# Sample attention of the first group: key pages transposed, scores and values of eight samples in column strips on TensorE, one softmax

## The edit

- Key pages are stored transposed by the host (128 dimensions on partitions, 4 KB rows as before).
- Each head's queries are spread by DVE once, in the preparation (`sample_spread_dve`), into 32-column weights that are zero except in the columns of one sample. The scores of a sample are then 8 matmuls (`sample_keys_pe`): heads 2j and 2j+1 go to the partitions 32j to 32j+31 of bank 3 of `pj`, for all 4 pages at once (512 columns), all samples accumulating in one bank.
- In iteration 3 there is one softmax for all samples (128 rows of 512), 5 matmuls that turn the weights, and a DVE spread of 128x2048. Values are 16 matmuls for each sample (`sample_values_pe`), of 16 columns of weights on 256 columns, again in strips 32j.
- Places: keys 0 and 1 in the preparation after tiles 1 and 2, keys 2 to 7 two in each of iterations 0 to 2, values 0 to 7 two in each of iterations 4 to 7, one after the third quarter and one at the end. The output follows in iteration 8.
- Pages have two buffers of 4 (`xb` and the joined `hnat` and `acc`). Key pages 0 and 1 are loaded during attention.
- The projections rotate over 3 banks in place of 4 in both groups (SB = 3).
- One transfer, `srow` (128x392), is added.

```diff
-RING, BANKS = 4, 4
+RING, BANKS, SB = 4, 4, 3
...
+        def sample_keys_pe(pe, s):
+            pe.wait_ge(s_spread, 2)
+            pe.wait_ge(s_paged[s % 2], 64 * (s // 2 + 1))
+            for e in range(2):
+                for j in range(4):
+                    m = pe.matmul(psamp[32 * j:32 * j + 32, :].rearrange("p (a b) -> p a b", b=P),
+                                  spread[:, s, 2 * j + e, :], pages[s % 2][:, :, 2 * j + e, :],
+                                  start=(s == 0 and e == 0), stop=(s == TS - 1 and e == 1))
+            m.then_inc(s_keyed, 1)
...
+        def sample_values_pe(pe, s):
...
+            for k in range(PAGES):
+                for j in range(4):
+                    m = pe.matmul(psamp[32 * j:32 * j + 2 * TS, 0:2 * P],
+                                  values[:, s, k * AH + 2 * j:k * AH + 2 * j + 2, :].rearrange("p n c -> p (n c)"),
+                                  pages[s % 2][:, k, 2 * j:2 * j + 2, :].rearrange("p n c -> p (n c)"),
+                                  start=(s == 0 and k == 0), stop=(s == TS - 1 and k == PAGES - 1))
+            m.then_inc(s_valued, 1)
...
             for j in range(4):
                 project(pe, gi, "bc", 0, j, H[gi], 0, DC, cols)
+                if gi == 0 and j == 0:
+                    sample_new_pe(pe)
+                if gi == 0 and j in (1, 2):
+                    sample_keys_pe(pe, j - 1)
...
-            if gi == 0:
-                for k, src in enumerate((qs, ks)):
-                    pe.wait_ge(s_natc, k) if k else pe.wait_ge(s_qs, AH)
-                    for n in range(AH):
-                        m = pe.transpose(pst[0:TS, n // 4, (n % 4) * P:(n % 4 + 1) * P], src[:, n, :], ident)
-                    m.then_inc(s_nat, 1)
...
                 pe.wait_ge(s_pairs, S + 1)
                 if gi == 0:
-                    pe.wait_ge(s_qrowc, s + 1)
-                    hold(pe, s_o64, s)
+                    pe.wait_ge(s_rowc, 2 * g + 2)
...
-            sampled = ssd and gi == 0
+            def sampled(late):
+                if gi == 0 and i < TS // 2 - 1:
+                    sample_keys_pe(pe, 2 * i + 2 + late)
+                if gi == 0 and i >= TS // 2 and i < TS:
+                    sample_values_pe(pe, 2 * i - TS + late)
+
             quarter(0, 0)
-            if sampled:
-                if s % (NP_ // 2):
-                    sample_turned(s - 1)
-                sample_rows()
             quarter(0, 1)
             if ssd:
                 broadcast()
             quarter(0, 2)
+            sampled(0)
...
             quarter(1, 3)
-            if sampled:
-                sample_values()
-                if s % (NP_ // 2) == NP_ // 2 - 1:
-                    sample_turned(s)
+            sampled(1)
...
             if ssd and gi == 0:
-                if s % (NP_ // 2):
-                    sample_out(s - 1)
-                products(0)
+                if i == TS // 2 - 1:
+                    sample_max_dve(dve, o)
                 inputs()
-                products(1)
                 gaps()
-                products(2)
                 decayed()
-                products(3)
-                sample_max()
+                if i == TS // 2 - 1:
+                    sample_weights_dve(dve, o)
+                sample_state()
                 carried()
-                sample_diag()
-                sample_state()
-                sample_shift()
                 sample_update()
-                sample_weights()
                 mixed()
...
+        def samples_pool(pool):
+            pool.wait_ge(s_in, 16 * N_IN)
+            state_load(pool, 0)
+            pages_pool(pool, "cache_k", 2)
+            pages_pool(pool, "cache_k", 3)
+            for s in range(NP_):
+                if s < 2:
+                    pages_pool(pool, "cache_k", 2 * s + 4)
+                    pages_pool(pool, "cache_k", 2 * s + 5)
+                elif s == 2:
+                    pages_pool(pool, "cache_v", 0)
+                    pages_pool(pool, "cache_v", 1)
+                elif s < 6:
+                    pages_pool(pool, "cache_v", 2 * s - 4)
+                state_store(pool, s)
+                if s + 1 < NP_:
+                    state_load(pool, s + 1)
+                if 2 < s < 6:
+                    pages_pool(pool, "cache_v", 2 * s - 3)
```

More of the change, by code:

```diff
@@ L94 @@
 CONST_AT, N_CONST = offsets(CONSTS)
+ROWS_OF = dict(slot=TS * 32, own=TS, halves=AH * TS, place=TS * TS)
+ROWS_AT, N_ROWS = offsets(ROWS_OF)
 def hold(eng, sem, value):
@@ new lines, in sample_out_pe, with sample_spread_dve @@
+        def sample_out_pe(pe):
+            pe.wait_ge(s_vsum, 4)
+            for e in range(2):
+                m = pe.matmul(psamp[:, 384 + 32 * e:384 + 32 * e + 32].rearrange("p (j s) -> p j s", s=TS),
+                              vsum[:, e * P:(e + 1) * P],
+                              ident.rearrange("p (j c) -> p j c", c=32)[:, :, TS * e:TS * e + TS], start=True, stop=True)
+            m.then_inc(s_vout, 1)
+        def sample_spread_dve(dve, o):
+            dve.wait_ge(s_qs, AH)
+            dve.wait_ge(s_srow, 16)
+            o.last(dve.memset(vsum, 0.0))
+            o.step(dve.memset(qrows[:, :, :], 0.0))
+            for e in range(2):
+                for m in range(2):
+                    r = slice(m * AD, (m + 1) * AD)
+                    dst = qrows.rearrange("p (j e) (f s m) -> p j e f s m", e=2, f=2, m=2)[r, :, e, e, :, m]
+                    ins = dve.tensor_copy(dst, qs[r, :, :].rearrange("p (j e) s -> p j e s", e=2)[:, :, e, :])
+                    if e and m:
+                        o.tell(ins, s_spread, 1)
+                    else:
+                        o.step(ins)
+            dve.tensor_tensor(spread[:, :, :, :], qrows[:, None, :, :].broadcast_to([P, TS, AH, 32]),
+                              sc("slot").rearrange("p (s c) -> p s c", c=32)[:, :, None, :].broadcast_to([P, TS, AH, 32]),
+                              ALU.mult).then_inc(s_spread, 1)
@@ new lines, in sample_sums_act, with sample_out_dve @@
+        def sample_sums_act(act):
+            act.wait_ge(s_valued, TS)
+            for j in range(4):
+                r = slice(32 * j, 32 * j + 2 * TS)
+                act.activation(vsum[r, :], psamp[r, 0:2 * P], ACT.Copy).then_inc(s_vsum, 1)
+        def sample_out_dve(dve):
+            dve.wait_ge(s_vout, 1)
+            dve.tensor_tensor(o64[:, :, :].rearrange("p (j e) s -> p e j s", e=2),
+                              onew.rearrange("p (j e s) -> p e j s", e=2, s=TS),
+                              psamp[:, 384:448].rearrange("p (e j s) -> p e j s", e=2, s=TS), ALU.add).then_inc(s_o64, 1)
@@ L1913, in turn_pe @@
         def turn_pe(pe):
-            for hd in range(PH - BANKS, PH):
+            for hd in range(PH - SB, PH):
                 been_read(pe, 0, "peer", hd, 0)
```

342 lines of the change are left out of this document (152 added, 190 removed).

## The program it belongs to

```python
kp = past_k.reshape(b, P, A_HEADS, 2, A_DIM)             # P = 512 past rows, 8 heads, 2 maps of 64
s_past = jnp.einsum('bqhmd,bkhmd->bhmqk', q, kp) * scale
s_new = jnp.einsum('bqhmd,bkhmd->bhmqk', q, k) * scale
a = diff_weights(jnp.concatenate([s_past, s_new], -1), lam)   # softmax(map 0) - lam * softmax(map 1)
o = (jnp.einsum('bhqk,bkhe->bqhe', a[..., :P], past_v)
     + jnp.einsum('bhqk,bkhe->bqhe', a[..., P:], v))
```

## Baseline

| | us |
|---|---|
| median of 3 runs (3772.3 to 3782.5) | 3779.34 |
| span of the profiled execution | 3778.5 |
| its "bc" tiles of the first group | 246.05 to 274.80 |
| its nine iterations of the first group's pairs, with `group_*` | 288.5 to 633.5 |
| its first matmul of the first group's "out" | 639.60 |

### Profiler output for the unedited kernel

One profiled execution on the slowest core, in us unless ns is written; L12 is line 12 of the kernel. 1 busy time (PEld: TensorE's weight loads), 2 busy tenths in 40 slices (PEclk: granted clock), 3 DMA queues, 4 the chain that ended last, 5 costly groups with the idle time before them and its releaser, 6 DMA issues.

```text
span 3778.5 us, 41398 instructions
## 1 busy us (share of the span) xinstructions
PE 3434.0 (91%) x15853; PEld 2901.5 (77%) x15853; DVE 2342.8 (62%) x3987; ACT 590.9 (16%) x1363; POOL 1053.7 (28%) x686
## 2 busy tenths in 40 slices
PE   8988887998989888886897779999999999999999
PEld 6865454876778666674687678899999999999988
DVE  2235655523878768758898888555555565555554
ACT  2222222011123222111155600000000000000000
POOL 0000110000023335425022223244444334444431
PEclk9988888997999898898898889999999999999999
DMA  4433545452379869989577889999999999999996
GB/s 177 143 133 134 189 165 176 146 173 88 134 303 406 322 267 366 356 336 360 189 305 293 323 317 374 414 363 388 393 392 392 373 414 394 389 389 382 390 379 261
DMA packets 221110, 1123.16 MB, mean 297 GB/s; under 512 B 24226, under 2 KB 63394, under 8 KB 111202
## 3 DMA queue, kind: packets, MB, share of 16 engines
q0 software_dynamic: 94688, 631.12, 43.3%
q1 hardware_dynamic: 123922, 473.14, 32.9%
q10 hardware_dynamic: 2304, 16.25, 1.1%
HBM read 1084.85 MB, written 35.56 MB: 297 GB/s over the span
## 4 chain that ended last, share of the span: by engine, by line
PE 70%; DVE 18%; DMA 4%; ACT 3%; issue 3%; SPq 1%; POOL 1%; DVEq 0%; ACTq 0%; another core or an unknown queue 0%
PE pj L335 22%; PE pj L2095 20%; PE pst L2062 18%; DVE acc L2010 3%; DVE gs L1998 2%; DMA gs<-in_peer_u,arena 2%; PE pst L998 2%; POOL gs L2048 1%; SPq L2227 1%; PE pj L1665 1%; DMA ring<-in_up 1%; PE pov L1466 1%; DVE arena L1098 1%; ACT mix L2197 1%; DVE arena L1097 1%
## 5 line engine op out<-in xcount | busy, mean ns | idle before, releaser
L2095 PE MATMUL pj<-arena,ring 128*128 128x248 f32 x4096 | 882.6, 375 | 27.2 <-DVE arena L2085 17.1
L2062 PE MATMUL pst<-hb,ring 128*128 128x248 f32 x4096 | 889.4, 376 | 14.2 <-DMA ring<-in_up 10.3
L2095 PEld LDWEIGHTS pj<-arena,ring 128*128 128x128 f32 x4096 | 783.3, 191 | 109.4 <-DVE arena L2085 17.5
L2062 PEld LDWEIGHTS pst<-hb,ring 128*128 128x128 f32 x4096 | 785.3, 192 | 96.6 <-DMA ring<-in_up 11.7
L2048 POOL DMA_INDIRECT gs<-in_peer_v,arena x272 | 487.3, 1792 | 925.1 <-DVE acc L2010 842.3
L2048 POOL DMA_INDIRECT gs<-in_peer_u,arena x272 | 481.2, 1769 | 906.2 <-DVE arena L1998 691.1
L2010 DVE SCALAR_TENSOR_TENSOR acc<-gs,arena,acc 128x2048 f32<-128x2048 f32 x271 | 636.5, 2349 | 60.5 <-DMA gs<-in_peer_v,arena 46.1
L1998 DVE CUSTOM_DVE_ANT_0 gs<-gs,hnat 128x2048 f32<-128x2048 f32 x272 | 622.8, 2290 | 47.4 <-DMA gs<-in_peer_u,arena 28.7
L335 PE MATMUL pj<-hb,ring 128*128 128x256 f32 x2048 | 489.5, 395 | 4.4 <-DVE hb L269 3.2
L335 PEld LDWEIGHTS pj<-hb,ring 128*128 128x128 f32 x2048 | 400.7, 199 | 70.6 <-issue 11.5
L335 PE MATMUL pj<-gs,ring 128*128 128x264 f32 x1792 | 450.9, 406 | 3.5 <-DVE gs L269 2.0
(11 more groups left out here) (412 smaller groups left out, 2530.5 us busy)
## 6 DMA issues: line engine op xcount, KB each, us to landing
ring<-in_w SPq DMA_DIRECT2D x160, 1024.0 KB, 5.2
ring<-in_up SPq DMA_DIRECT2D x128, 1024.0 KB
ring<-in_down SPq DMA_DIRECT2D x256, 512.0 KB
xb<-in_cache_k POOLq DMA_DIRECT2D x32, 512.0 KB, 5.0
xb<-in_cache_v POOLq DMA_DIRECT2D x32, 512.0 KB, 4.2
gates<-mix ACTq DMA_DIRECT2D x15, 1024.0 KB
mix<-gates SPq DMA_DIRECT2D x16, 960.0 KB
gs<-in_peer_u,arena POOLq DMA_INDIRECT x272
```

The source lines that it names most:

```text
L2062: m = pe.matmul(pst[:, j % 2, 0:TD], ring[:, j % 2, c * P:(c + 1) * P], hb[:, c, XT:TA], start=(c == 0), stop=(c == DC - 1))
L2095: m = pe.matmul(sums(n), value_tile(n)[:, k * P:(k + 1) * P], wt[:, r % SLOTS * EG + k, :], start=(k == 0), stop=(k == EG - 1))
```

## Timing with the edit

The kernel now needs 3.4% less time.

The changed kernel takes 3652.1 us (median of 4 runs, 3646.4 to 3655.9) against 3780.9 us for the kernel before in the same comparison; the ratio is 0.966, 95% interval 0.964 to 0.968. Five more runs on another chip gave 3655.4 us and a ratio of 0.967 (0.965 to 0.969). The direction and, in the main, the mechanism came out as forecast, the gain was 129 us in place of 109.

A forecast was written before the change was run, and what follows sets the result against it. Bound taken: a chain of small steps hopping between PE and DVE, PE after the change. Stage terms put the start of "out" at 531.0 against 639.6, 108.6 us less, giving a median of 3670.7 us, range 3652 to 3706.

The forecast's parts named there:

- a loop whose period is a chain of small steps: Old first-group iteration, 37.2 us: waits hop between PE and DVE, mostly for sample attention, and no engine fills it.
- The set of matmuls: PE work for one sample's keys or values, four strips at a time: 2.05 us, taken as the lower bound.
- the other end: Rival for one sample's keys or values: strips don't overlap, 6.9 us each, whole kernel 3744; chance 0.07.
- Both rivals on overlap: Strips overlap only two at a time, 3.7 us a sample, 3697, chance 0.10; or not at all, 6.9, 3744, chance 0.07.
- The sign that was named: In the changed profile, a sample's scores take about 2 us, with starts 0.11 us apart if right, 0.43 if wrong.
- The loop under PE: DVE's steps behind PE's through one changed iteration form a loop of about 20.5 us, so PE is the bound.
- The page wait: Iteration 2: PE waits 4.5 us for key page set 6, loaded only after the scan state's store and load.
- The transfers: Rival: transfers bind the new iterations, five taking 27.5 us, 21 more in all, whole kernel 3692; chance 0.08.
- The clock as a loss: Rival: PE stays at 1.2 GHz in the new iterations, 140 us more, 3810, slower than before; chance 0.03.
- the sum: Stage times added up to the start of "out": 531.0 against 639.6, 108.6 us less, so a median of 3670.7.
- the frame: PE work of one changed iteration, with two samples' matmuls at 4.1 us: 23.4 us.
- the clock: Half-clock allowances: 2 us in iteration 1, 5 in iteration 5, 2 in the norms, 4 at the start of "out".

The follow-up runs named there:

- The cuts: Kernel before, three of four page products cut to 16 columns, or three of four pages' value matmuls left out; "out" starts at 625.5 or 628.4 against 639.6.
- The repeat: The changed kernel run once more, unchanged, on another chip: 3655.4 us, ratio 0.967; "out" starts at 518.6 us.
- the pair: Kernel before with both the page products and the value matmuls cut as above: "out" starts at 601.4 us, 38 us earlier.
- the woven kernel: Changed kernel with the two group steps' transposes and row matmuls put between a sample's matmuls and projection quarters: "out" starts at 522.3 against 517.2 us.

## Afterwards

### Why the prediction was right or wrong

- *The bound.* Right that no engine filled the old iteration and that all of PE, DVE and the hops had to shrink. Wrong in "a loop whose period is a chain of small steps": in such a loop each saving would have counted in full, and 14 of 50 and 11 of 41 us did. The cuts fit two near-equal bounds, PE's own work and the chain, and the clock has a part; this is argued, not shown. That the change gets 122 us because it cuts both and takes the query row's copy from ahead of `broadcast` is my reading; of its parts only the strips (67 us) are measured.
- *The set of matmuls.* 2.05 us forecast, 1.92 measured; 6.9 for the other end, 7.05 measured. Both rivals on overlap are out: four records start within 0.02 us. The sign that was named, starts 0.11 us apart, is right only as a mean (16 records in 1.85 us from the start of a set to the next matmul): the records start in fours, and the 0.054 us that was read from `outputs` as the least distance is none. Nothing was added for a change of tiling mode; the rows show about 0.1 us for each (last section), which lie inside the 1.85 us and the quarters of 1.98.
- *DVE.* 13.4 us left forecast, 13.8 in iteration 6. The loop under PE 20.5 forecast, 20.1 measured.
- *The page wait.* 4.5 us forecast in iteration 2, 4.2 measured plus 1.4 for the set behind it; its cause (POOL's order) is shown.
- *The transfers.* Not binding in any iteration, with 0.90 busy in iteration 6 and 0.96 in iteration 3.
- *The clock as a loss.* It did not stay at half in the frames: 1.00 in iterations 3, 4, 6 and 7.

The step that failed is the sum, in two of its terms. By stages, forecast and measured:

| | forecast | measured |
|---|---|---|
| iteration 0 starts | 288.2 | 287.6 |
| iteration 0, first group step | 30.3 | 29.5 |
| iterations 1 and 2 | 53.3 | 53.5 |
| iterations 3 and 4 | 43.9 | 42.4 |
| second group step | 12.0 | 12.0 |
| iterations 5, 6, 7 | 75.2 | 69.2 |
| iteration 8 | 16.0 | 16.1 |
| norms, start of "out" | 12.1 | 6.9 |
| "out" starts (the last term counted in) | 531.0 | 517.2 |

First, the frame: 23.4 us forecast, 22.4 measured. `broadcast` was read as 2.28 us from an iteration in which it ran partly at half clock; at full clock it is 1.94 (346.23 to 348.17). Two sets are 3.7 from start to start in place of 4.1, and `states` 0.4 in place of 0.7. That is 1.0 us for each frame, in part hidden in iterations 1 and 2 by a clock that cost 3.0 in place of 2 and by the slow set; with iterations 0 and 3 and a start 0.6 us earlier it makes about 6.6 us of the 13.8. Second, the clock: I had put 13 us for it (2, 5, 2 and 4), by the old kernel's second group step. The changed kernel shows 3.0 in iteration 1, 2.0 in 5, 0.8 in the norms and none in "out", which ran at full clock from its start: 7.2 us less. A further 6.8 us of the miss lie behind the start of "out", which the sum left as it was: 3132.1 us in this profile in place of 3138.9. The repeat had 3139.4 there, so these are scatter and no step of the prediction. That the first comparison came out at the very edge of the range is in part bad luck; the repeat's 3655.4 lies inside it.

### What to carry to other kernels

If outputs have 32 columns or fewer, give each of four independent products its own strip of 32 PSUM partitions and issue them in turn: here 16 fp32 records of 512 columns went from 7.05 to 1.92 us. When a stage hops between engines, don't read a saving from the busy time of one of them: cut each in turn and both together. Here the pair gave 38 us, and the two alone 14 and 11. Read the durations of a new frame from rows at the clock at which it will run, and count what the order of a queue puts ahead of a transfer before blaming the transfer.

### What the runs showed of the hardware

- The records of four strips start within 0.02 us of each other. Issued strip by strip, a strip's first record starts while four of the strip before are still to start: with 4 records a strip the order costs nothing (1.94 us), with 8 a strip a set takes 4.54 in place of 1.92.
- The page "TensorE: Matmul & The Clock Gate" of the Trainium skill, section "Why this matters for your kernels", gives 2.38 times for three strips; no run here has three. With four, this case shows 7.05 / 1.92 = 3.7 times.
- A change between full-width matmuls and strips costs about 0.1 us, an estimate from starts in iteration 2. Two quarters with full-width matmuls before and behind them take 3.57 us (357.97 to 361.54), 1.78 each; the quarter at 366.72, with strips before and behind it, takes 1.98. The two sets of a frame bring four such changes, some 0.4 us of its 22.4.
- The granted clock fell after waits of only 1.9 us in the woven kernel (1.85 us before the row at 418.58, 0.50 from 420.1 on) and stayed at 1.00 behind both steps when full-width matmuls filled the waits. So a saved wait can be lost to it.
